# Writing out TensorE's loop over the expert pairs in a two-layer decoder kernel

**Profile.** The page is one execution under the profiler, slowest core; times in us unless marked ns, Lnnn a source line. Parts: engine busy times, 40 slices in busy tenths (PEclk is TensorE's granted clock), DMA queues, the critical chain, the costliest instruction groups (busy, mean ns, idle before and its releaser), DMA issues.

```text
span 1597.5 us, 21130 instructions
## 1 busy us (share of the span) xinstructions
PE 1525.7 (96%) x8063; PEld 1315.0 (82%) x8063; DVE 1200.1 (75%) x1198; ACT 930.0 (58%) x769; POOL 60.7 (4%) x81
## 2 busy tenths in 40 slices
PE   4998999989899889999999999999999999999997
PEld 3977999989898577888888888887888888887886
DVE  3783444434568379898888899888989989888885
ACT  3423433334452256777767777776777776776773
POOL 3112000000011100000000000000000000000000
PEclk8999999999999989999999999999999999999999
DMA  9516445534432439999979999997999998998990
GB/s 287 157 32 194 158 158 167 173 136 158 158 87 62 158 107 356 371 363 384 371 285 341 376 368 374 368 356 288 361 375 369 371 371 291 378 369 311 371 355 30
DMA packets 207919, 429.29 MB, mean 269 GB/s; under 512 B 9168, under 2 KB 58256, under 8 KB 207824
## 3 DMA queue, kind: packets, MB, share of 16 engines
q1 hardware_dynamic: 202912, 424.67, 75.0%
q0 software_dynamic: 1984, 2.10, 0.8%
q10 hardware_dynamic: 2928, 1.18, 0.4%
HBM read 425.55 MB, written 2.37 MB: 268 GB/s over the span
## 4 chain that ended last, share of the span: by engine, by line
issue 66%; PE 26%; DVE 5%; DMA 1%; POOL 1%; ACT 1%; SPq 0%; ACTq 0%; POOLq 0%; DVEq 0%
PE bank L499 23%; DVE work L1266 2%; DMA ring<-in_w_in 1%; PE bank L590 1%; PE bank L466 1%; POOL rstd_tok L1591 1%; DVE r L1119 1%; PE bank L485 1%; PE bank L476 1%; DVE w_lo L1092 0%; DVE r L1164 0%; DVE work L1172 0%; ACT w_hi L898 0%; ACT h L950 0%; DVE work L1231 0%
## 5 line engine op out<-in xcount | busy, mean ns | idle before, releaser
L1525 DVE TENSOR_TENSOR w_lo<-ring,w_hi 128x2048 fp32r<-128x2048 f32 x320 | 731.0, 2289 | 96.5 <-ACT w_hi L1032 95.7
L1032 ACT ACTIVATE w_hi<-ring 128x2048 fp32r<-128x2048 f32 x320 | 613.4, 1919 | 180.8 <-PE bank L740 180.8
L740 PE MATMUL bank<-w_hi,x_hi 128*128 128x512 f32 x896 | 355.3, 397 | 5.8 <-issue 4.1
L740 PE MATMUL bank<-w_hi,x_lo 128*128 128x512 f32 x896 | 349.5, 390 | 0.0
L740 PE MATMUL bank<-w_lo,x_hi 128*128 128x512 f32 x896 | 348.7, 389 | 0.0
L499 PE MATMUL bank<-x_hi,w_hi 128*128 128x288 f32 x704 | 212.1, 301 | 10.7 <-DVE x_lo L1098 10.7
L499 PE MATMUL bank<-x_lo,w_hi 128*128 128x288 f32 x704 | 209.8, 298 | 0.0
L499 PE MATMUL bank<-x_hi,w_lo 128*128 128x288 f32 x704 | 209.0, 297 | 0.0
L740 PEld LDWEIGHTS bank<-w_hi,x_hi 128*128 128x128 f32 x896 | 168.2, 188 | 42.3 <-DVE w_lo L1525 4.8
L740 PEld LDWEIGHTS bank<-w_hi,x_lo 128*128 128x128 f32 x896 | 168.1, 188 | 36.0
L740 PEld LDWEIGHTS bank<-w_lo,x_hi 128*128 128x128 f32 x896 | 168.4, 188 | 33.0
(11 more groups left out here) (216 smaller groups left out, 1807.4 us busy)
## 6 DMA issues: line engine op xcount, KB each, us to landing
ring<-in_w_e_gate SPq DMA_DIRECT2D x112, 1024.0 KB, 7.2
ring<-in_w_e_up SPq DMA_DIRECT2D x112, 1024.0 KB, 7.4
ring<-in_w_e_down SPq DMA_DIRECT2D x112, 1024.0 KB, 6.9
ring<-in_w_in SPq DMA_DIRECT2D x16, 1024.0 KB, 9.1
ring<-in_w_ff_gate SPq DMA_DIRECT2D x14, 1024.0 KB, 5.1
ring<-in_w_ff_up SPq DMA_DIRECT2D x14, 1024.0 KB, 5.1
ring<-in_w_ff_down SPq DMA_DIRECT2D x14, 1024.0 KB, 4.9
ring<-in_w_out SPq DMA_DIRECT2D x8, 1024.0 KB, 7.6
```

The source lines that it names most:

```text
L740: ins = mm(out, x, w[slot][:, columns], start=(first and n == 0), stop=(last and n == 2), skip_group_check=True)
L1032: A(w_hi[(CUT0 + p) % SPLIT][:, :], ring[(START + p) % SLOTS][:, :], ACT.Copy).then_inc(hi_done, 1)
L1525: V.tensor_tensor(w_lo[(CUT0 + p) % SPLIT][:, :], ring[(START + p) % SLOTS][:, :], w_hi[(CUT0 + p) % SPLIT][:, :].bitcast(F32), ALU.subtra ...
```

**Starting point.**

| | before |
|---|---|
| time, median of 3 runs | 1600.26 us (1600.11 to 1600.94) |
| the profiled execution's own time | 1599.27 us |
| span of the profile, first to last instruction | 1597.5 us |
| mean granted TensorE clock | 0.981 of full speed |
| TensorE matmuls (PE) busy | 1525.7 us, 96% |
| TensorE weight loads (PEld) busy | 1315.0 us, 82% |
| VectorE (DVE) busy | 1200.1 us, 75% |
| ScalarE (ACT) busy | 930.0 us, 58% |
| DMA | 429.29 MB, mean 269 GB/s |
| instruction queue q8 | 68 packets, 1.11 MB |

**Computes.**

```python
def moe_swiglu(h, w_router, w_gate, w_up, w_down):   # h (288, 1024), w_gate and w_up (8, 1024, 3584), w_down (8, 3584, 1024)
    logits = (h @ w_router).astype(jnp.float32)
    top_logit, top_e = lax.top_k(logits, 2)
    gates = jax.nn.softmax(top_logit, axis=-1)
...
    def expert_block(args):          # up to 128 tokens of one expert
        tok, e = args
        xb = h_pad[tok]
        return (jax.nn.silu(xb @ w_gate[e]) * (xb @ w_up[e])) @ w_down[e]
...
    return jnp.zeros((T, D), h.dtype).at[sorted_tok].add(y_assign * w_assign[:, None])
```

**Change tried.** TensorE's loop over the first three pairs becomes a loop of the program that generates the code: the instructions of items 0 to 5 are emitted one after the other, with `j` a number instead of a register. The functions called, the order of TensorE's matmuls, the semaphores and the code of all other engines stay. The later loop from item 7 stays a loop.

```diff
-            with pe.Fori(0, PAIRS - 1) as j:
+            for j in range(PAIRS - 1):
                 item(2 * j, 0, 4 * j, j + PAIRS - 1, "hold")
                 item(2 * j + 1, 1, 4 * j, j + PAIRS - 1, "pair", j + 1)
             item(N_EXPERTS - 2, 0, 4 * (PAIRS - 1), N_EXPERTS - 2, "alone")
```

**Outcome.** About level: a run takes 0.29% less time than it did.

The kernel takes 1596.13 us (median of 12 runs, 1594.9 to 1596.86) against 1600.0 us before (median of 12 runs beside them). The ratio is 0.9971, with a 95% interval of 0.9963 to 0.9978: 3.5 to 5.9 us faster. The profiled execution has a span of 1593.1 us, against 1597.5 us before.

What follows compares the result with a forecast made beforehand. TensorE was taken to bound the stretch and set the end. Two jumps of 2.32 us removed give 4.6 us, with no gain for constants: 1600.3 - 4.6 = 1595.7 us, between 1594.4 and 1597.2.

Steps and rivals of the forecast that it cites:

- Where the change acts: TensorE, 680 to 1590 us: it is the bound; longest wait is "issue", 4.1 us; weight queue has room.
- The price of a jump: TensorE's two backward jumps between pairs: each costs 2.69 - 0.37 = 2.32 us, so removing both gains 4.6 us.
- Constants in place of register arithmetic: Counts of TensorE's waits become constants instead of register values; given no gain.
- Straight code does not run slower: TensorE's written-out items: not slower by itself, 275 matmuls started in 60 us against 270 in the loop.
- The feared stalls of a longer program: Six newly written-out items: TensorE awaits instructions 2.1 us each, 12.6 us, giving 1608 us; chance of slower 0.04.
- That no wait would return: Pair boundaries: VectorE's catching up at jumps might hide a wait, shrinking the gain; dismissed because the third boundary speaks against it.

Runs made afterwards that it cites:

- hint: Kernel before, with TensorE's three-pass loop kept and built with `hint_back_edge=True`, order of work, register arithmetic and both jumps unchanged: 1595.61 us.
- dve_hint: Kernel after the change, with VectorE's loop over the second and third pair built with `hint_back_edge=True`: 1596.27 us in a single execution.

**Why the prediction was right, and the step that missed.**

The intervals below run from TensorE's first matmul of one event to that of the next, all from the timelines (us). A pair is two items, and its scatter ends it; the jumps of the kernel before lie just behind the scatters of pair 1 and pair 2. "Announced" means that the loop is built with `hint_back_edge=True` (runs "hint" and "dve_hint"); "one jump left" is the loop over two pairs, with the third written out.

| from, to | before | written out (the change) | loop, jump announced | one jump left | written out, VectorE's jump announced |
|---|---|---|---|---|---|
| first weight matmul of item 0, scatter of pair 1 | 245.97 | 246.06 | 245.98 | 245.93 | 246.04 |
| scatter of pair 1, of pair 2 | 249.25 | 246.99 | 246.95 | 248.94 | 247.00 |
| scatter of pair 2, of pair 3 | 249.26 | 247.68 | 247.44 | 247.66 | 247.00 |
| scatter of pair 3, of item 6 | 125.03 | 125.03 | 125.03 | 125.04 | 125.03 |

**The cause.** The loop's two backward jumps each left TensorE idle for 2.07 us in "issue", on an engine that sets the end; writing the pairs out removes both. The first interval that holds a jump shrinks by 2.26 us, the second by 1.58 us, 3.84 us together, and the medians differ by 1600.0 - 1596.13 = 3.87 us. The first and last intervals, which hold no jump, stay within 0.1 us. Two runs show that it is neither the registers nor a jump as such. With the loop kept and only the jump announced, the time was 1595.61 us and both spells were gone. With four jumps to a near target added to the straight code it was 1595.93 us, with 0.13 us from the last scatter matmul to the next weight matmul, where two of the jumps lie. For the fetch of the target's instructions speaks the instruction queue. The loop brings in 68 packets and the straight code 64, and the four extra ones lie about the two jumps; in the 10 us about the first place it is two packets with the plain loop (2.07 us idle), one with the jump announced (no spell) and none with the near jumps (no spell). That TensorE stood still until these packets had landed is the author's reading: the traces show spell and packets side by side, not the one waiting for the other.

**Where the change acts: right.** The prediction took TensorE to be the bound, from a wait list in which "issue" stood first and in which the weight queue waited 646.9 us for free slots. Afterwards that queue still waits 641.9 us, and the time fell with TensorE's idle time.

**The price of a jump: right.** It was read from the starts of a pair's last scatter matmul and of the next pair's second weight matmul, 2.69 us apart with a jump and 0.37 us without, so 2.32 us, rather than as the 2.07 us of the wait list. After the change the same two matmuls stand 0.36 us apart at the first boundary, so the jump had cost 2.33 us. The wait list falls short by about 0.25 us: 0.16 us in which the matmul before the spell is still recorded as busy (0.29 us), though without a jump the next one started after 0.13 us, and 0.09 us by which the second weight matmul follows the first more slowly (0.32 us instead of 0.23). The price isn't fixed: where the third pair was written out and one jump left, that jump left TensorE idle for 1.75 us, and its interval is 248.94 - 246.99 = 1.95 us longer than that of the straight code.

**Constants in place of register arithmetic: right.** They were given no gain. The loop with its jump announced keeps the arithmetic and is as fast as the straight code (1595.61 against 1596.13 us).

**Straight code does not run slower: right.** The feared stalls of a longer program, 2.1 us in each of the six newly written-out items or 12.6 us, don't appear. The straight program brings in 64 packets of instructions, the loop 68, and with one jump left it was 66: two more for each jump. The rest is the same for both. In the second pair, between 840 and 1060 us, the loop's second pass brings in 8 packets and the straight code 8, so this pass fetched as much as the straight code did, and writing it out added no fetching.

**That no wait would return: wrong, by about 0.7 us.** The prediction named the risk that a wait for VectorE returns when TensorE no longer pauses, and dismissed it, because the boundary behind the third pair had passed without a jump and without a wait. That boundary was no fair witness: VectorE doesn't jump there. VectorE has one backward jump of its own, behind the second pair, and stands idle for 2.72 us at it before the change. TensorE's jump fell at the same place and covered it. With TensorE's gone, TensorE waits 0.62 us for a low part, which is why the second interval gains only 1.58 us where the first gains 2.26. The same wait stood, with 0.60 us, where only the third pair was written out, and, with 0.42 us, where the loop was kept and its jump announced. With the change and VectorE's jump announced as well, it was gone and the interval was 247.00 us instead of 247.68, equal to the one before it. So of the 4.6 us forecast about 0.7 us came back as this wait, and the gain was 3.87 us. That the time itself, 1596.13 us, lies only 0.4 us from the 1595.7 us forecast is in part luck: the sum started from 1600.3 us, 0.3 us above the median measured beside the change.

**What the profile's span adds by chance.** The two spans differ by 4.4 us, more than the 3.84 us of the intervals. Up to the first scatter the profiled execution after lies 0.70 us behind the one before (825.82 against 825.12 us); behind item 6's scatter it gains 1.3 us more. There TensorE waits 2.43 us for the low part of the results (y_lo) in both kernels, and then scatters. The windows of 9 us about this place, about equally far from the scatter, before (with the 2 us behind the wait's end by themselves) and after (busy us of PE, PEld, DVE, ACT and POOL, then the granted clock, the DMA share and GB/s):

```profile
1446.00:1455.00 9.00, 6.57 (x30) 5.89 (x29) 7.82 (x15) 3.07 (x3) 0.00 (x0) 0.81 0.82 303
...
1449.00:1451.00 2.00, 2.00 (x10) 2.00 (x10) 1.54 (x5) 0.34 (x1) 0.00 (x0) 0.50 1.03 367
```

```profile
1443.00:1452.00 9.00, 6.57 (x35) 5.65 (x35) 8.86 (x15) 4.21 (x4) 0.00 (x0) 1.00 0.79 294
```

Before, the granted clock fell to 0.50 after that wait (in the two microseconds; 0.81 over the nine), and from the first scatter matmul to item 7's first weight matmul took 3.63 us; after, it was 1.00 over the nine and the same work took 2.29 us. This 1.3 us isn't the change's: with the loop kept and announced the same stretch took 3.57 us, and with one jump left 2.36 us, at the same wait of 2.43 us (granted clock 0.81 and 1.00 over 9 us).

**What to carry to other kernels.**

Look for "issue" in the waits of the engine that sets the end: at a loop's head it was a backward jump here, and its price is the boundary with the jump less the same boundary without one (2.3 us, paid at the end of each pass but the last). A loop of few, long passes can be written out, or kept with its closing jump announced, which here was worth the same (1596.13 and 1595.61 us, against 1600 us). When two engines loop over the same work their jumps can fall together, as TensorE's (2.07 us idle) and VectorE's (2.72 us) did here behind the second pair; before counting on the whole gain of one, look whether another engine's jump lies behind it.

**What was not expected of the hardware.**

Jumps did not all cost the same: 2.07 us idle for each jump back over a whole pair, and nothing to be seen for jumps back over one wait (0.13 us from matmul to matmul, as in the straight code). In the one execution with VectorE's jump announced, an idle spell moved more than it went: the spell behind the second pair shrank from 2.92 to 0.26 us, and a new one of 3.37 us appeared in item 7, while two packets of its instructions were brought in; why there is open. After the same wait of 2.43 us TensorE's clock sometimes fell and sometimes didn't (0.81 or 1.00 over the 9 us about it), which alone moves a profiled span by 1.3 us and so can pass for a third of this change's effect.
